# Two decoder layers with expert lookup: queries of later blocks and embedding products moved behind V row 7 of a head, scores behind row 10, two square roots ahead of copies

## The chip, the cores and the metric

The kernel runs on one core of a Trainium2 chip. The metric is the device time of one execution in microseconds (us); less is better. Engines are named TensorE (PE), VectorE (DVE), ScalarE (ACT), GpSimd (POOL) and SyncE (SP). Each works through its own instructions in order and waits on semaphores for the others. A DMA that SP or POOL issues is carried out by the core's DMA engines.

## The reference, cut to what matters

```python
for i in range(DEPTH):                       # 2 layers, 512 tokens, width 1024
    mix = hybrid_mixer(x, ...)               # retention, dilated attention, mLSTM
    x1 = layer_norm(DN_ALPHA * x + mix, ...)
    y = peer(x1, peer_wq[i], peer_keys[i], peer_u[i], peer_v[i])
    e = sigmoid(x1 @ ple_wg[i] + ple_bg[i]) * (p[i] @ ple_wp[i])
    x = layer_norm(DN_ALPHA * x1 + y + e, ...)

def peer(x, wq, sub_keys, expert_u, expert_v):     # 8 heads, 16 rows for each token and head
    qry = (xf @ wq).reshape(T, 8, 2, 128)
    sc = einsum('thpc,hpnc->thpn', qry, sub_keys)  # scores against 2 x 128 keys
    ...                                            # top 16 of each half, top 16 of their sums: eidx
    g = softmax(top_s)
    a = gelu(einsum('td,tkd->tk', xb, expert_u[ib]))
    return einsum('tk,tkd->td', a * gb, expert_v[ib])
```

All is float32. For each token and head, 16 rows of `expert_u` and 16 rows of `expert_v` (1024 wide, out of 16384) are looked up.

## The kernel before

A layer has two parts. The mixer runs first, from a list of steps (`MIXER_STEPS`), and ends with the output product, the first norm and the queries of block 0's first heads. Then comes the expert lookup. It goes over 32 pairs n = (block b of 128 tokens, head h), h fastest, and in each pair over 16 rows k. The text writes U row (n, k) and V row (n, k) for the 128 gathered rows (one for each token of the block, 512 KB) of pair n and place k.

*GpSimd* issues the gathers, in order: U row (n + 1, k), V row (n, k), U row (n + 1, k + 1), and so on (`gather_u`, line 560, `gather_v`, line 569). U rows have eight buffers, V rows eight. A U row's gather waits until VectorE has used the row eight places earlier, a V row's until that V row has been used: by TensorE (`v_free`), or by VectorE (`v_added`) where `on_vector` says so. In pairs 2 to 7 these are rows 0, 4, 8 and 12, in the other pairs none (but for every second row of the last).

*VectorE* does `dot_products(n)`: for each k it waits for U row (n, k), multiplies it with the tokens and sums (line 1077), and then does a small step towards the choice of rows of later heads (`halves_step` in odd pairs, `pairs_step` in even ones). Behind dot 1 stands `weights(n - 1, 1)`, behind dot 9 `weights(n, 0)` (both line 1109), each of which waits for ScalarE's gelu of eight dots. Where row k - 3 of pair n - 1 is VectorE's, `add_row(n - 1, k - 3)` follows dot k (line 1126). `add_ple` of an embedding product stands behind dot `PLE_ROW` of the pair after it.

*ScalarE* goes through pair n in this order: `gelu(n, 0)`, `diagonals(n, 0)`, `gelu(n, 1)`, `diagonals(n, 1)` (which turn weights into diagonal matrices for TensorE), then `copy_q` and `copy_s` of the pair's query and scores, or the sigmoid of its embedding product, then in even pairs `choice(n + 2)` and `choice(n + 3)` (exponentials, with a table load), and then `gelu(n + 1, 0)`.

*TensorE* does at the head of pair n what `pair_steps(n)` lists, and then for each V row the product with its diagonal, two halves of 512 columns (line 1627). In the list stand, in pair 1, the queries and scores of block 0's heads 4 to 7 and the transposes of the first norm's blocks 1 to 3; in pairs 2 to 9 (`REST_AT`) the query of head n - 2 for the 384 tokens of blocks 1 to 3, (h, 1), with line 1433, and its scores, with line 1454, which wait for ScalarE's `copy_q`; in pairs 16 to 19 and 21 to 24 (`PLE_AT`) one of eight embedding products (lines 1588 to 1592):

```python
for step, i in pair_steps(n):
    ...
for k in range(TOPK):
    ...                                   # wait for the diagonals and for V row (n, k)
    for m in range(2):
        ins = e.matmul(bank[m][:, :], diag[:, k, :], vrow[i % VR][:, m * 512:(m + 1) * 512], ...)
    ins.then_inc(v_free, 1)
```

*SyncE* loads the query weights of a head (1 MB, two buffers) as soon as the query two places earlier is done.

In pair 1 VectorE also does the first norm of blocks 2 and 3 (`LN1_AT`: behind dots 1 and 4). Each of them waits for ScalarE's square root (lines 787 and 869).

Of the kernel before, what the change touches and what calls it, by code (L numbers as in the profile page):

```python
# [35 lines left out]
NB = SEQ // P  # L36
# [29 lines left out]
VHALF = (NB * PH - 1) * TOPK  # L66
SR, RR, PC = 5, 6, D // 2
HALF = TOPK // 2
WEIGHT_ROW, VLAG, PLE_ROW = 1, 3, 5


MIXER_STEPS = (
# [25 lines left out]
REST_AT = {n + (3 if FIRST == 6 else 2): n for n in range(FIRST)}  # L98
PLE_AT = {16: 0, 17: 1, 18: 2, 19: 3, 21: 4, 22: 5, 23: 6, 24: 7}
# [96 lines left out]
def build(nc, a, out):  # L196
    turns = bank_turns()
    keep_w, mixer_w = a["keep"].shape[1], a["mixer"].shape[1]
    with ExitStack() as ctx:
# [203 lines left out]
        def end_layer(e, layer, lead=False):  # L403

            e.sem_inc(arrived, 1)
            if lead:
                e.wait_ge(arrived, 5)
                e.sem_clear(layer_range)
                e.sem_inc(layer_done, 1)
            e.wait_ge(layer_done, layer + 1)  # L410
            e.sem_inc(passed, 1)
# [181 lines left out]
        def _(e):  # L593
            e.wait_ge(keep_in, 16)
            for l in range(DEPTH):
# [35 lines left out]
                def copy_q(i):  # L631

                    h, g = i
                    if before(i) is not None:
                        e.wait_ge(*work_done("s", before(i)))
                    if g == 0:
                        src = work_read(e, "q", i)[:, 0:2 * P].rearrange("p (x t) -> p x t", x=2)
                        e.copy(qT_first, src).then_inc(work_freed("q", i), 1)
                    else:
                        w = SPANS[g][1] - SPANS[g][0]  # L640
                        for s in range(2):
                            e.copy(qT[:, s, 0:w], work_read(e, "q", i, s)[:, 0:w]).then_inc(work_freed("q", i, s), 1)
                    e.drain()
                    e.sem_inc(q_copied, 1)

                def copy_s(i):

                    h, g = i
                    if g == 0:
                        if h >= SR:  # L650
                            e.wait_ge(chosen_rows, h - SR + 1)
                        src = work_read(e, "s", i)[:, 0:2 * NKEYS].rearrange("p (x n) -> p x n", x=2)
                        e.copy(sc_first[:, h % SR], src).then_inc(work_freed("s", i), 1)
                    elif g == 1:
                        for s in range(2):
                            src = work_read(e, "s", i, s)[:, 0:3 * NKEYS].rearrange("p (b n) -> p b n", b=3)
                            e.copy(sc_rest[:, :, h, s, :], src).then_inc(work_freed("s", i, s), 1)
                    else:
                        if h >= SR:
                            e.wait_ge(chosen_rows, h - SR + 1)  # L660
                        for s in range(2):
                            src = work_read(e, "s", i, s).rearrange("p (b n) -> p b n", b=NB)
                            e.copy(sc_first[:, h % SR, s, :], src[:, 0, :])
                            e.copy(sc_rest[:, :, h, s, :], src[:, 1:NB, :]).then_inc(work_freed("s", i, s), 1)
                    e.drain()
                    e.sem_inc(s_copied, 1)
# [112 lines left out]
                for n in range(PAIRS):  # L779
                    steps = pair_steps(n)  # L780
                    if n == 1:
                        for b in range(2, NB):
                            if b == NB - 1:
                                copy_q((4, 0))
                                copy_s((4, 0))
                            e.wait_ge(var_ready, 3 + b)
                            e.sqrt(rstd[:, 0:1], rstd[:, 0:1]).then_inc(std_ready, 1)
                    for step, i in steps:
                        if step == "x1":
                            for m in range(2):  # L790
                                src = work_read(e, "x1", i, m).rearrange("p (k t) -> p k t", k=4)
                                e.copy(xT[:, 4 * m:4 * m + 4, i * P:(i + 1) * P], src).then_inc(work_freed("x1", i, m), 1)
                            e.drain()
                            e.sem_inc(x1T_ready, 1)
                        elif step == "q" and i[1] != 1 and i != (4, 0):
                            copy_q(i)
                        elif step == "s" and i[1] != 1 and i != (4, 0):
                            copy_s(i)
                    if n > 0:
                        gelu(n, 0)  # L800
                    diagonals(n, 0)
                    if n > 0:
                        gelu(n, 1)
                    if n % PH == PH - 1 and n + 1 < PAIRS:
                        copy_x(n // PH + 1)
                    if n in LN_AT:
                        e.wait_ge(var_ready, 3 + NB + LN_AT[n])
                        e.sqrt(rstd[:, 0:1], rstd[:, 0:1]).then_inc(std_ready, 1)
                    diagonals(n, 1)
                    for step, i in steps:  # L810
                        if step == "q" and i[1] == 1:
                            copy_q(i)
                        elif step == "s" and i[1] == 1:
                            copy_s(i)
                        elif step == "ple":
                            if i > 0:
                                e.wait_ge(ple_added, i)
                            src = work_read(e, "ple", i, 0)
                            e.activation(ple_s, src[:, :], ACT.Sigmoid).then_inc(work_freed("ple", i, 0), 1)
                            e.drain()  # L820
                            e.sem_inc(ple_gate, 1)
                    if n % 2 == 0 and n + 2 < PAIRS:
                        choice(n + 2)
                        choice(n + 3)
# [568 lines left out]
        def _(e):  # L1393
# [26 lines left out]
            for l in range(DEPTH):  # L1420
# [157 lines left out]
                def embedding(u):  # L1578

                    c, b = divmod(u, NB)  # L1580
                    if b == 0:
                        e.wait_ge(ple_wg_in, 16 * (c + 1))
                        e.wait_ge(ple_wp_in, 16 * (c + 1))
                    if u == 0:
                        e.wait_ge(pT_in, 32)
                    ps = work_fill(e, "ple", u, 0)
                    for k in range(KT):
                        e.matmul(ps[:, :], xT[:, k, b * P:(b + 1) * P], wg[:, k, :], start=(k == 0), stop=False)  # L1588
                    e.matmul(ps[:, :], ones[0:1, :], bg[0:1, c * PC:(c + 1) * PC], start=False, stop=True).then_inc(work_filled("ple", u, 0), 1)
                    ps = work_fill(e, "ple", u, 1)  # L1590
                    for k in range(2):
                        ins = e.matmul(ps[:, :], pT[:, k, b * P:(b + 1) * P], wp[:, k, :], start=(k == 0), stop=(k == 1))  # L1592
                    ins.then_inc(work_filled("ple", u, 1), 1)
# [10 lines left out]
                for n in range(PAIRS):  # L1604
                    for step, i in pair_steps(n):
                        if step == "x1":
                            x1_transposes(i)
                        elif step == "q":
                            if i[1] != 0:
                                e.wait_ge(x1T_ready, NB)  # L1610
                            query(i)
                        elif step == "s":
                            score(i)
                        elif step == "ple":
                            embedding(i)
                    b, h = divmod(n, PH)
                    if h == 0 and b >= 1:
                        e.wait_ge(y_added, b)
                    for k in range(TOPK):
                        i = n * TOPK + k  # L1620
                        if k % HALF == 0:
                            e.wait_ge(diag_ready, tensor_rows(i + HALF))
                        if on_vector(i):
                            continue
                        e.wait_ge(v_in[i % VR], (l * (PAIRS * TOPK // VR) + i // VR + 1) * 16)
                        for m in range(2):
                            ins = e.matmul(bank[m][:, :], diag[:, k, :], vrow[i % VR][:, m * 512:(m + 1) * 512], start=(h == 0 and k == 0), stop=(h == PH - 1 and k == (TOPK - 2 if b == NB - 1 else TOPK - 1)))  # L1627
                        ins.then_inc(v_free, 1)
                end_layer(e, l)


# [38 lines left out]
```

## Time and profile before

| | us |
|---|---|
| median of 3 runs (lowest to highest) | 3446.77 (3446.35 to 3449.32) |
| the profiled execution, its time | 3447.63 |
| the profiled execution, its span | 3445.8 |
| TensorE busy (products) | 2920.6, 85% |
| VectorE busy | 2160.6, 63% |
| GpSimd busy | 1983.9, 58% |
| ScalarE busy | 688.7, 20% |
| V row products, line 1627 | 1867.2 in 3840 instructions |
| gathers, 1073.87 MB | 78.9% of 16 DMA engines' span |

Shares are of the span, from one profiled execution. Each engine's busy time is an average over stages with different limits: the mixer of a layer takes roughly the first 310 us of its half, the lookup the rest.

### The profile page before, as it was taken

How to read it: one execution, taken by the hardware profiler on the slowest of the kernel's cores; microseconds unless marked ns; L12 is line 12 of the kernel's file. 1: busy time of each engine (PE TensorE's matmuls, PEld its weight loads, DVE VectorE, ACT ScalarE, POOL GpSimd, SP SyncE). 2: the span in 40 equal slices, each digit the busy share in tenths (PEclk: the TensorE clock that was granted, in tenths of full speed). 3: DMA queues.
4: the chain of work that ended last, by engine and by line, in shares of the span. 5: the costliest groups of instructions: out<-in, count | busy, mean ns of one | idle time of the engine just before them, and what ended most of it. 6: DMA issues, size and time to landing. Idle time of an engine off the chain costs nothing.

```text
span 3445.8 us, 26089 instructions
## 1 busy us (share of the span) xinstructions
PE 2920.6 (85%) x7696; PEld 1287.8 (37%) x7696; DVE 2160.6 (63%) x5012; ACT 688.7 (20%) x1722; POOL 1983.9 (58%) x2100
## 2 busy tenths in 40 slices
PE   8999888888778989877799998888887789798776
PEld 4555533343223323322245554333432233233222
DVE  1436777776666767775514367777766676676754
ACT  1231211111112212121112312111211122121210
POOL 0002476667776767777500135766677767677775
PEclk9999999999999999999999999999999999999999
DMA  4215999999999999999832069999999999999998
GB/s 142 75 49 186 345 407 404 405 398 408 407 409 406 406 407 400 407 409 409 336 135 73 32 212 353 406 405 405 396 409 407 410 402 408 404 403 405 409 409 333
DMA packets 360801, 1174.43 MB, mean 341 GB/s; under 512 B 36946, under 2 KB 75986, under 8 KB 360404
## 3 DMA queue, kind: packets, MB, share of 16 engines
q0 software_dynamic: 294912, 1073.87, 78.9%
q1 hardware_dynamic: 63284, 98.59, 8.2%
q8 instruction: 61, 1.00, 0.1%
q10 hardware_dynamic: 2464, 0.31, 0.1%
q14 instruction: 80, 0.66, 0.0%
HBM read 1170.54 MB, written 2.10 MB: 340 GB/s over the span
## 4 chain that ended last, share of the span: by engine, by line
PE 39%; DMA 32%; POOL 17%; issue 7%; DVE 4%; ACT 1%; DVEq 0%; ACTq 0%; SPq 0%; POOLq 0%
DMA arena<-in_peer_v,rows 22%; PE bank L1627 12%; POOL arena L569 9%; DMA arena<-in_peer_u,rows 8%; POOL arena L560 8%; PE bank L1433 5%; PE bank L1406 5%; PE yv L1406 4%; PE bank L1588 3%; PE yv L1564 2%; DVE arena L1077 2%; PE yv L1484 1%; PE bank L1564 1%; PE bank L1592 1%; DMA arena<-in_w_in 1%
## 5 line engine op out<-in xcount | busy, mean ns | idle before, releaser
L1627 PE MATMUL bank<-arena 128*128 128x512 f32 x3840 | 1867.2, 624 | 454.1 <-DMA arena<-in_peer_v,rows 436.9
L1077 DVE CUSTOM_DVE_ANT_0 arena<-arena,xps 128x1024 f32<-128x1024 f32 x1024 | 1245.9, 1219 | 757.7 <-DMA arena<-in_peer_u,rows 744.5
L1627 PEld LDWEIGHTS bank<-arena 128*128 128x128 f32 x3840 | 696.2, 194 | 1608.5 <-DMA arena<-in_peer_v,rows 811.4
L569 POOL DMA_INDIRECT arena<-in_peer_v,rows x1024 | 974.4, 952 | 470.3 <-issue 241.2
L560 POOL DMA_INDIRECT arena<-in_peer_u,rows x1024 | 972.2, 949 | 455.1 <-issue 276.6
L622 ACT ACTIVATE arena<-keep,arena 128x128 f32<-128x128 f32 x960 | 294.4, 388 | 698.7 <-DVE arena L1109 688.4
L610 ACT ACTIVATE arena<-arena 128x8 f32<-128x8 f32 x128 | 27.0, 211 | 1301.5 <-DVE arena L1077 1301.5
L1433 PE MATMUL bank<-xT,arena 128*128 128x128 f32 (+1 forms) x1024 | 227.8, 381 | 1.9 <-ACTq L762 1.5
L1406 PE MATMUL bank<-arena,xT 128*128 128x512 f32 (+1 forms) x448 | 190.1, 581 | 6.3 <-DMA arena<-in_w_in 4.2
L1433 PEld LDWEIGHTS bank<-xT,arena 128*128 128x128 f32 x1024 | 156.0, 191 | 75.7 <-issue 9.6
L1406 PE MATMUL yv<-arena,xT 128*128 128x512 f32 (+1 forms) x320 | 133.5, 572 | 0.0
L1406 PEld LDWEIGHTS bank<-arena,xT 128*128 128x128 f32 x448 | 85.9, 195 | 101.7 <-issue 92.7
L546 POOL TENSOR_TENSOR arena<-arena,normg 128x256 f32<-128x256 f32 x8 | 5.8, 724 | 191.0 <-ACTq L734 191.0
L1588 PE MATMUL bank<-arena,xT 128*128 128x512 f32 x256 | 112.5, 592 | 0.0
L1406 PEld LDWEIGHTS yv<-arena,xT 128*128 128x128 f32 x320 | 61.2, 196 | 62.9 <-issue 61.2
L1077 DVE DVE_READ_ACCUMULATOR2_ANT arena<- 128x1 f32 x1024 | 84.2, 82 | 0.0
L542 POOL MEMSET arena<- 128x3 f32 x8 | 0.4, 100 | 142.5 <-PE xps L1502 142.5
L1588 PEld LDWEIGHTS bank<-arena,xT 128*128 128x128 f32 x256 | 48.6, 190 | 61.2 <-issue 61.2
L1564 PE MATMUL yv<-arena,xT 128*128 128x512 f32 x160 | 69.6, 592 | 0.0
L537 POOL TENSOR_TENSOR arena<-arena 128x512 f32<-128x512 f32 x8 | 10.1, 1263 | 95.4 <-DVEq L1163 95.4
L1126 DVE SCALAR_TENSOR_TENSOR yv<-arena,yv 128x1024 f32<-128x1024 f32 x46 | 58.9, 1280 | 1.3
L610 ACT ACT_TABLE_LOAD x42 | 53.9, 1283 | 1.5
(288 smaller groups left out, 1908.4 us busy)
## 6 DMA issues: line engine op xcount, KB each, us to landing
arena<-in_peer_wq SPq DMA_DIRECT2D x32, 1024.0 KB, 15.4
arena<-in_w_in SPq DMA_DIRECT2D x12, 2048.0 KB, 8.1
arena<-in_peer_u,rows POOLq DMA_INDIRECT x1024, 11.2
arena<-in_peer_v,rows POOLq DMA_INDIRECT x1024, 11.2
arena<-in_w_out SPq DMA_DIRECT2D x4, 2048.0 KB, 8.1
arena<-in_ple_wg SPq DMA_DIRECT2D x4, 2048.0 KB, 20.4
arena<-in_mixer SPq DMA_DIRECT2D x2, 2112.0 KB, 19.7
ln<-in_ln SPq DMA_DIRECT2D x8, 512.0 KB, 7.8
```

Source lines behind the costliest of these rows:

```text
L560: e.indirect_dma_start(urow[i % UR], None, a["peer_u"], bass.IndirectOffsetOnAxis(ap=rows[:, n % RR, k:k + 1], axis=0)).then_inc(u_in[i % ...
L569: e.indirect_dma_start(vrow[i % VR], None, a["peer_v"], bass.IndirectOffsetOnAxis(ap=rows[:, n % RR, k:k + 1], axis=0)).then_inc(v_in[i % ...
L610: e.activation(act_d[:, lo:hi], dots[:, n % 2, lo:hi], ACT.Gelu).then_inc(gelu_done, 1)
L622: e.activation(diag[:, k, :], ident, ACT.Copy, scale=wgt[:, n % 2, k:k + 1]).then_inc(diag_ready, 1)
L1077: e.tensor_tensor_reduce(r, r, xps[:, :], 1.0, 0.0, ALU.mult, ALU.add, dots[:, n % 2, k:k + 1]).then_inc(u_free, 1)
L1126: e.scalar_tensor_tensor(yv[:, :], vrow[i % VR], w, yv[:, :], ALU.mult, ALU.add).then_inc(v_added, 1)
L1406: ins = e.matmul(ps[:, 0:w], xT[:, k, i * P:(i + 1) * P], wt[:, k, :], start=(k == 0), stop=(k == KT - 1))
L1433: ins = e.matmul(ps[:, at:at + hi - lo], wq[m % 2][:, k, n * P:(n + 1) * P], xT[:, k, lo:hi], start=(k == 0), stop=(k == KT - 1))
L1484: ins = e.matmul(ps[:, :], wt[:, k, i * P:(i + 1) * P], xT[:, k, :], start=(k == 0), stop=(k == KT - 1))
L1564: ins = e.matmul(ps[:, :], xT[:, k, b * P:(b + 1) * P], wt[:, k % 4, side * 512:(side + 1) * 512], start=(k == 0), stop=(k == KT - 1))
L1588: e.matmul(ps[:, :], xT[:, k, b * P:(b + 1) * P], wg[:, k, :], start=(k == 0), stop=False)
L1627: ins = e.matmul(bank[m][:, :], diag[:, k, :], vrow[i % VR][:, m * 512:(m + 1) * 512], start=(h == 0 and k == 0), stop=(h == PH - 1 and k ...
```

## The change

The query and the scores of (h, 1) no longer stand at the head of pairs 2 to 9 on TensorE: the query stands behind the product of V row 7 (`MID_ROW`), the scores behind that of row 10 (`S_ROW`). An embedding product stands behind V row 7 of its pair instead of at its head, and VectorE's `add_ple` behind dot 10 of the next pair instead of dot 5. On ScalarE, in pair 1, the square roots of the first norm's blocks 2 and 3 both stand ahead of the copies of query and scores (4, 0); before, these copies stood between the two. The order of all other instructions stays.

```diff
-WEIGHT_ROW, VLAG, PLE_ROW = 1, 3, 5
+WEIGHT_ROW, VLAG, PLE_ROW = 1, 3, 10
+MID_ROW, S_ROW = 7, 10
...
                         for b in range(2, NB):
-                            if b == NB - 1:
-                                copy_q((4, 0))
-                                copy_s((4, 0))
                             e.wait_ge(var_ready, 3 + b)
                             e.sqrt(rstd[:, 0:1], rstd[:, 0:1]).then_inc(std_ready, 1)
...
-                        elif step == "q" and i[1] != 1 and i != (4, 0):
+                        elif step == "q" and i[1] != 1:
                             copy_q(i)
-                        elif step == "s" and i[1] != 1 and i != (4, 0):
+                        elif step == "s" and i[1] != 1:
                             copy_s(i)
...
-                        elif step == "q":
+                        elif step == "q" and i[1] != 1:
                             if i[1] != 0:
                                 e.wait_ge(x1T_ready, NB)
                             query(i)
-                        elif step == "s":
+                        elif step == "s" and i[1] != 1:
                             score(i)
-                        elif step == "ple":
-                            embedding(i)
...
                         ins.then_inc(v_free, 1)
+                        if k == MID_ROW and n in REST_AT:
+                            e.wait_ge(x1T_ready, NB)
+                            query((REST_AT[n], 1))
+                        elif k == S_ROW and n in REST_AT:
+                            score((REST_AT[n], 1))
+                        elif k == MID_ROW and n in PLE_AT:
+                            embedding(PLE_AT[n])
```

## Rows read from the trace of the kernel before

**Rows 1.** The page: the span in 40 slices, GB/s that the DMA engines moved in each.

```profile
GB/s 142 75 49 186 345 407 404 405 398 408 407 409 406 406 407 400 407 409 409 336 135 73 32 212 353 406 405 405 396 409 407 410 402 408 404 403 405 409 409 333
```

**Rows 2.** Stretches of layer 1: busy us of each engine, granted clock, DMA share, GB/s.

```profile
640.00:720.00 80.00, 64.43 (x166) 30.21 (x164) 57.63 (x125) 16.51 (x45) 52.76 (x57) 0.91 1.03 404
740.00:750.00 10.00, 10.00 (x26) 4.50 (x25) 6.95 (x20) 3.97 (x9) 6.00 (x7) 1.00 0.95 349
```

**Rows 3.** The chain that ended last, 490 to 600: start us, us, what.

```profile
505.27 10.33 PE bank L1433 x32
...
516.20 1.60 PE bank L1454 x12
...
549.63 10.33 PE bank L1433 x32
```

**Rows 4.** ScalarE (ACT) in order of time, 500 to 600: start, us, line, operation, idle before.

```profile
510.53 0.48 ACT L642 COPY arena<-bank 128x384 f32<-128x384 f32 x1 [0.87 <-PE bank L1433]
...
517.84 0.48 ACT L657 COPY arena<-bank 128x384 f32<-128x384 f32 x1 [0.19 <-PE bank L1454]
523.01 0.21 ACT L610 ACTIVATE arena<-arena 128x8 f32<-128x8 f32 x1 [4.69 <-DVE arena L1077]
...
562.20 0.48 ACT L657 COPY arena<-bank 128x384 f32<-128x384 f32 x1 [0.19 <-PE bank L1454]
...
564.77 1.28 ACT L610 ACT_TABLE_LOAD   x1
```

**Rows 5.** VectorE (DVE) in order of time, 500 to 600.

```profile
530.16 0.23 DVE L1109 SCALAR_TENSOR_TENSOR arena<-arena 128x8 f32<-128x8 f32 x1
...
537.27 1.28 DVE L1126 SCALAR_TENSOR_TENSOR yv<-arena,yv 128x1024 f32<-128x1024 f32 x1
```

**Rows 6.** The page's costliest groups and the lines view: busy us, mean ns, idle before.

```profile
L1077 DVE CUSTOM_DVE_ANT_0 arena<-arena,xps 128x1024 f32<-128x1024 f32 x1024 | 1245.9, 1219 | 757.7 <-DMA arena<-in_peer_u,rows 744.5
...
L1051 DVE TENSOR_TENSOR arena<-arena,keep 128x1024 f32<-128x1024 f32 x28 | 34.3, 1225 | 1.0
...
L1002 DVE TENSOR_TENSOR arena<-arena 128x512 f32<-128x512 f32 x28 | 19.4, 692 | 1.0
```

**Rows 7.** GpSimd (POOL) in order of time, 500 to 600.

```profile
512.72 0.94 POOL L569 DMA_INDIRECT arena<-in_peer_v,rows  x1 [0.30 <-issue]
...
519.80 0.94 POOL L569 DMA_INDIRECT arena<-in_peer_v,rows  x1 [2.42 <-PE bank L1627]
...
538.83 0.94 POOL L569 DMA_INDIRECT arena<-in_peer_v,rows  x1 [0.66 <-DVE yv L1126]
```

**Rows 8.** DMA issues: page's whole span, then issues of 430 to 435, then of 460 to 470.

```profile
arena<-in_peer_v,rows POOLq DMA_INDIRECT x1024, 11.2
...
arena<-in_peer_v,rows POOLq DMA_INDIRECT x3, 6.9
...
arena<-in_peer_v,rows POOLq DMA_INDIRECT x5, 7.9
```

**Rows 9.** TensorE (PE) in order of time, 500 to 600.

```profile
517.64 10.46 PE L1627 MATMUL bank<-arena 128*128 128x512 f32 x24
...
541.27 8.36 PE L1627 MATMUL bank<-arena 128*128 128x512 f32 x12 [3.12 <-DMA arena<-in_peer_v,rows]
```

**Rows 10.** Waits of the whole span (us, times, longest); then chain and ACT rows of pair 1.

```profile
DVE arena L1109 <- ACT arena L610: 21.9, 4, 11.0
...
DVE rstd L869 <- ACT rstd L787: 16.7, 2, 9.0
...
391.48 6.37 DMA arena<-in_peer_wq
...
413.68 0.21 ACT L610 ACTIVATE arena<-arena 128x8 f32<-128x8 f32 x1
```

**Rows 11.** PE and ACT in order of time, 1060 to 1180 (embedding products).

```profile
1067.76 7.03 PE L1588 MATMUL bank<-arena,xT 128*128 128x512 f32 x16
...
1086.34 0.21 ACT L610 ACTIVATE arena<-arena 128x8 f32<-128x8 f32 x1 [5.90 <-DVE arena L1077]
```

## The prediction

> **What bounds the kernel now.** I read the slices of the page first. From the sixth slice of a layer to its last but one the DMA engines move 395 to 410 GB/s [rows 1]: the gathers of U and V rows are the bound, and what the other engines do costs time only where it makes the gathers late. The stretches say the same of the pairs with queries: a DMA share of 1.03 at 404 GB/s while TensorE is busy 64 of 80 us [rows 2]. The reader is to see how little is left to win there: the one stretch of 10 us in which the gathers thin out stands at 349 GB/s, so (409 - 349)/409 x 10 = 1.5 us are lost in it.
>
> The chain of waits then runs through TensorE: the query of pair 3 starts at 505.27, that of pair 4 at 549.63 [rows 3], a period of 44.4 us. This is no sign that TensorE is the bound. The query stands at the head of the pair, the V rows wait behind it in their eight buffers, and TensorE has caught up before the next head (it waits 3.12 us for a V row at 541.27 [rows 9]).
>
> What matters for the change is ScalarE's order, which the diff leaves alone. After the second half of a pair's diagonals it copies the query, then the scores, then (even pairs) takes two heads' exponentials, and only then comes `gelu(n + 1, 0)`. Now the copies of pair 3 start at 510.53 and end at 517.84 + 0.48 = 518.3, and the gelu at 523.01 has waited 4.69 us for VectorE [rows 4]: the copies lie in a gap. VectorE needs that gelu in `weights(n + 1, 0)`, behind its dot 9 (530.16 for pair 4 [rows 5]).
>
> **Query and scores: removed and moved.** No instruction goes or is added. The query (10.33 us) moves from the head of pair n behind V row 7, the scores (1.60) behind row 10 [rows 3]. Taken away is the wait of the V rows behind the query. POOL feels it as 2.42 us at 519.80 [rows 7], but its gathers land 11.2 us after their issue in the median [rows 8], so something is always in flight; I count as gain only the 1.5 us a layer above.
>
> Added is a wait. V row (n, 7) is gathered right behind U row (n + 1, 7), so TensorE reaches the query when VectorE is at dot 7 of pair n + 1, two dots before it needs `gelu(n + 1, 0)`. ScalarE stands in `copy_q`, then in `copy_s` until row 10 and the scores are through; VectorE stands in `weights(n + 1, 0)`. Queued behind it on VectorE are dots 10 and 11 and `add_row(n, 8)`, since in pairs 2 to 7 row 8 is one of VectorE's; and POOL's gather of V row (n + 1, 0) needs that buffer. POOL is in order, so all gathers stand. There is no slack at this gate: POOL already waits 0.66 us there for `add_row` (538.83 [rows 7]).
>
> From the issue of V row (n, 7) to that gate, each step once:
> - landing: 6.9 us in a queue that has just refilled, 7.9 before pair 2's query, 11.2 in a full one [rows 8]. I take 6.9, since the queue has run dry by then.
> - row 7: 10.46 us for 6 rows is 1.7 [rows 9]; with the query 12.1. Rows 9 and 10: 3.4.
> - scores to the last copy: 516.20 to 518.3, 2.1 [rows 3, 4].
> - even pairs only: from the end of the copies (562.20 + 0.48) over the exponentials to the end of the gelu's table load (564.77 + 1.28), 3.4 [rows 4].
> - gelu 0.21 and weights 0.23 [rows 4, 5], 0.5 with the hand-overs.
> - two dots of 1.22, their steps of the next heads (0.69 when VectorE's pair is odd, 2 x 1.23 when even) and `add_row`, 1.28 [rows 5, 6]: 4.4 behind an even pair, 6.2 behind an odd one.
>
> Sums: even 6.9 + 12.1 + 3.4 + 2.1 + 3.4 + 0.5 + 4.4 = 32.8; odd 31.2. Now the same way takes 538.83 - 512.72 = 26.1 us [rows 7]. From the gate to the issue of the next V row 7 are 14 gathers of 0.94 + 0.30 [rows 7], 17.4 us, so a pair takes 50.2 (even) or 48.6 us (odd) against 44.4.
>
> Pair by pair, POOL falls behind: pair 2 lands in 7.9, so 33.8 - 26.1 = 7.7; pairs 3 to 7 add 4.2, 5.8, 4.2, 5.8, 4.2. From pair 8 no V row is VectorE's; the first gather held is U row (10, 2), behind dot 10 of pair 9, three gathers on from the old gate (29.8 now). There the way is 6.9 + 12.1 + 5.1 (three rows) + 2.1 + 3.4 + 0.5 + 1.2 = 31.3, so 1.5 more; pair 9, without exponentials, adds nothing. In all 33.4 us a layer. Of this 11.2 - 6.9 = 4.3 comes out of what was in flight, and the 1.5 of the old dip goes away: 27.6 a layer, 55 in two layers. POOL's 1.24 us for a gather is little below the 1.28 that 512 KB take at 409 GB/s, so later stages give nothing back.
>
> The Trainium skill (ScalarE: Activation LUTs, What ACT_TABLE_LOAD costs) gives a switch of tables 2.66 us with its drain; the row shows 1.28. By the page each even pair would take two times 1.38 more, in all 4 x 2 x 2.8 = 22 us, and the sum would be 77 instead of 55; I stay with the row.
>
> **Embedding products.** They move behind V row 7 of pairs 16 to 24, and `add_ple` from dot 5 to dot 10. Here, too, ScalarE (sigmoid) stands until they are through, but only for the first bank, 7.03 us of eight products [rows 11] and the bias. Now the gelu has 5.90 us of slack behind the sigmoid [rows 11]. Afterwards from landing: row 1.7, products about 8, two table loads of 1.3, even pairs 2 more for exponentials, weights and a dot 2: some 14 to 16 us. The first gather that this holds is U row (n + 2, 2), 21 gathers or 26.0 us behind the issue of V row (n, 7). With 11.2 us to landing the way is 25 to 27, with 6.9 it is 21 to 23. So the cover is what is in flight, it gives up at most 1 to 2 us, and I cost the move at nothing; were the cover gone, each of the 16 products would cost up to 1.5 us, 24 in all.
>
> **The square roots.** VectorE waits 9.0 and 7.7 us (16.7 in two layers [rows 10]) for the third norm's root, which stands behind the copies of query (4, 0). Moved ahead, that wait goes to zero, and dots 5 to 8 of pair 1 come 9 us sooner. What is late next is right behind: `weights(1, 0)` waits 11.0 us (21.9 in all over four waits) for `gelu(1, 0)` [rows 10], which ends at 413.68 behind the four queries and the transposes, and neither moves. So the wait there grows by what the other shrinks: gain nothing. Five gathers move forward into the stretch in which the weights of query 6 load alone (issued 391.48, 6.37 us [rows 10]); TensorE needs them just then. At full sharing that is late by 1 MB of gathers, 2.5 us, at best by nothing: I take 1 us a layer.
>
> **Sum.** 55 + 2 = 57 us. The profiled execution took 3447.63 (span 3445.8 and 1.8 around it), 0.9 above the median of the runs, so 3446.8 + 57 = **3504**. A difference of 0.2%, 7 us, is about what a measurement here tells from no change.
>
> **Rivals.**
> *The rings hide it.* Eight U buffers are eight dots, and with the V rows beside them 16 x 1.28 = 20 us of gathers, more than VectorE's stall. That is 18.1 us from V row 7's landing to the weights (21.5 in even pairs) less the 6 us that VectorE needs for dots 8 and 9 anyway: 12 to 15 us. For it: the U side alone would hold. Against it: the V side, with POOL already waiting at 538.83 for `add_row`. Then only the dips go: 3447 - 3 = 3444, no change. It decides if POOL can pass V row (n + 1, 0).
> *Faster.* The root's 16.7 us are a true gain and the rings hide the rest: 3447 - 17 - 3 = 3427. For it: the wait is VectorE's, and the U gathers hang on its dots. Against it: the 11.0 us wait right behind. It decides if the wait for `gelu(1, 0)` does not grow.
> *Slower by far.* TensorE idles some 7 us in each pair while POOL stands (32.8 - 26.1), and the query then runs at the lower of the clock's two levels, 1.2 instead of 2.4 GHz. Rows after an idle stretch are slow now: 12 products take 8.36 us at 541.27 instead of half of 10.46 [rows 9], with the mean granted clock at 0.91 in this stretch [rows 2]. Against it: five rows stand between the idle stretch and the query. At half speed a query takes 10.3 more, seven times a layer: 3504 + 145 = about 3650. The Trainium skill (TensorE: Matmul & The Clock Gate, Part 1) makes half speed the state that idleness brings, released by activity; by that rule, too, the rows ahead of the query should pay first.
>
> **How the numbers follow.** Forecast 0.68, hidden 0.11, faster 0.13, far slower 0.08. The forecast's own range: the landing may be 1.5 longer with a query's weights beside it (6 x 1.5 x 2 = 18 more), the embedding cover may go (24 more), and the gate may bind in half of the pairs only (28 less): 3475 to 3545. With the hidden case the range is 3444 to 3545. Chances: faster 0.13, within 0.2% 0.11, slower 0.76.
>
> **What would show it.** Right: VectorE's wait at line 1109 for the gelu grows from 21.9 us to some 12 to 15 us in each of 16 pairs, POOL's wait for `add_row` or the dots to near 10 us a pair, query starts stand 48 to 50 us apart, and the GB/s of the sixth to ninth slices fall to about 365 (404 x 44.4 / 49.4). Wrong: GB/s unchanged in these slices, or a short wait at line 1109 (then ScalarE gets the copies earlier than I think), or the time of pair 1 shrinking by the root's wait.

## The result

The changed kernel takes 3538.9 us (median of 5 runs, 3533.7 to 3541.1) beside 3446.4 for the kernel before in the same rounds: 1.0264 times as long, 95% interval 1.0250 to 1.0278, or 92.5 us more. The forecast was 3504 with a range of 3475 to 3545, from 3444 with the hidden case. The profiled execution's span is 3539.3.

The page's slices after (GB/s) are those of [rows 1] with two dents:

```profile
GB/s 151 82 26 227 316 372 352 383 349 371 407 409 410 409 407 400 407 409 405 347 138 72 29 245 317 369 355 364 365 377 407 409 409 409 407 403 407 408 404 341
```

The sixth to tenth slices stand at 349 to 383 instead of 398 to 408, and so do those of layer 2; these are pairs 2 to 9. From the eleventh slice on, where the embedding products lie, the rate is what it was.

The chain of waits of the changed kernel, from 561 to 612 in layer 1 (start us, us, what), answers to [rows 3]:

```profile
573.64 6.83 DMA arena<-in_peer_v,rows
580.51 7.10 PE bank L1623 x12
587.61 10.32 PE bank L1431 x32
597.93 3.43 PE bank L1623 x8
601.37 1.35 PE bank L1452 x12
602.74 0.48 ACT arena L658
603.32 1.28 ACT L605
...
605.33 1.28 ACT L611
606.62 0.22 ACT arena L611
606.87 0.23 DVE arena L1107
...
610.24 1.29 DVE yv L1124
611.53 0.26 issue
611.79 0.94 POOL arena L570
```

It is the way of the forecast, step by step: V row (4, 5) lands, TensorE does it and the two rows behind it up to (4, 7), the query (line 1431 now), two V rows and the scores; ScalarE copies, loads the table of the exponentials and that of the gelu; VectorE takes the weights (line 1107), two dots and `add_row` (line 1124); and only then does GpSimd issue the next gather. VectorE, TensorE and GpSimd in order of time show the same from the side of those who wait (start, us, line, idle before and what ended it; these answer to [rows 5, 7, 9]):

```profile
554.47 0.23 DVE L1107 SCALAR_TENSOR_TENSOR arena<-arena 128x8 f32<-128x8 f32 x1 [13.80 <-ACT arena L611]
...
606.87 0.23 DVE L1107 SCALAR_TENSOR_TENSOR arena<-arena 128x8 f32<-128x8 f32 x1 [15.46 <-ACT arena L611]
```

```profile
561.18 0.94 POOL L570 DMA_INDIRECT arena<-in_peer_v,rows  x1 [10.64 <-DVE yv L1124]
...
611.79 0.94 POOL L570 DMA_INDIRECT arena<-in_peer_v,rows  x1 [11.06 <-DVE yv L1124]
```

```profile
538.34 10.48 PE L1431 MATMUL bank<-xT,arena 128*128 128x384 f32 x32
...
587.45 10.48 PE L1431 MATMUL bank<-xT,arena 128*128 128x384 f32 x32
...
637.76 10.48 PE L1431 MATMUL bank<-xT,arena 128*128 128x384 f32 x32
```

VectorE stands 13.8 us (odd pair 3) and 15.5 us (even pair 4) for the gelu, GpSimd 10.6 and 11.1 us for the buffer of V row (n, 8). Queries start 49.1 and 50.3 us apart instead of 44.4. The waits of the whole span (us, times, longest):

```profile
DVE arena L1107 <- ACT arena L611: 414.1, 36, 19.6
```

These were 21.9 us in four waits [rows 10].

### The profile page after: what moved, and what is told of

It reads as the page before. It is cut to its first block, busy times and chain, and to the rows that moved or that the text cites. A ratio compares the mean times of both kernels' runs of the same rounds, so it can differ in the third digit from the quotient of the medians.

```text
span 3539.3 us, 26089 instructions
## 1 busy us (share of the span) xinstructions
PE 2929.5 (83%) x7696; PEld 1298.6 (37%) x7696; DVE 2138.6 (60%) x5012; ACT 690.3 (20%) x1722; POOL 1987.1 (56%) x2100
## 4 chain that ended last, share of the span: by engine, by line
PE 43%; DMA 27%; POOL 13%; DVE 8%; issue 6%; ACT 2%; DVEq 1%; ACTq 0%; SPq 0%; POOLq 0%
DMA arena<-in_peer_v,rows 22%; PE bank L1623 15%; POOL arena L570 7%; POOL arena L561 6%; PE bank L1431 6%; PE bank L1404 5%; DVE arena L1075 4%; DMA arena<-in_peer_u,rows 4%; PE yv L1404 4%; PE bank L1586 3%; PE yv L1562 2%; PE yv L1482 1%; PE bank L1562 1%; PE bank L1590 1%; DMA arena<-in_w_in 1%
## 5 line engine op out<-in xcount | busy, mean ns | idle before, releaser
L1107 DVE SCALAR_TENSOR_TENSOR arena<-arena 128x8 f32<-128x8 f32 x128 | 28.3, 221 | 416.6 <-ACT arena L611 414.1
L1431 PE MATMUL bank<-xT,arena 128*128 128x128 f32 (+1 forms) x1024 | 232.2, 387 | 11.7 <-DMA arena<-in_peer_wq 10.2
L1431 PEld LDWEIGHTS bank<-xT,arena 128*128 128x128 f32 x1024 | 160.3, 197 | 85.7 <-DMA arena<-in_peer_wq 10.6
L643 ACT COPY arena<-bank 128x384 f32<-128x384 f32 x32 | 15.3, 479 | 380.5 <-PE bank L1431 380.5
```

The lines of the kernel that those rows point to most:

```text
L1107: e.scalar_tensor_tensor(wgt[:, n % 2, lo:hi], act_d[:, lo:hi], grec[:, 0:1], gexp[:, b, lo:hi], ALU.mult, ALU.mult).then_inc(wgt_ready, 1)
L1431: ins = e.matmul(ps[:, at:at + hi - lo], wq[m % 2][:, k, n * P:(n + 1) * P], xT[:, k, lo:hi], start=(k == 0), stop=(k == KT - 1))
```

## The experiments

Each has its own runs of the kernel before beside it, with medians of 3445 to 3447; ratios are to these.

**The three parts of the change, each alone.** First the square roots:

```diff
-                            if b == NB - 1:
-                                copy_q((4, 0))
-                                copy_s((4, 0))
                             e.wait_ge(var_ready, 3 + b)
...
```

> The kernel before with only the square roots moved ahead of the copies. Theory A (the root's wait only moves to the gelu of pair 1, and the U gathers that come sooner delay the weights of query 6 by some 6 us a layer): 3459, with a wait of TensorE of about 5 us for these weights and a wait of VectorE for the gelu of pair 1 of about 19 us. Theory B (the 16.7 us of waits for the roots are a gain): 3430. Theory C (nothing but a moved wait): 3446.

It took 3460.0 us, ratio 1.0044 (1.0030 to 1.0058), 15 us more (10 to 20 by the interval; in the trace the gathers behind pair 1 are 6.5 us later in layer 1 and 5.0 more in layer 2). TensorE in pair 1 of layer 1 (in order of time) shows where:

```profile
395.54 0.71 PE L1445 MATMUL bank<-arena 128*128 128x128 f32 x4 [0.55 <-ACTq L643]
402.44 5.64 PE L1430 MATMUL bank<-xT,arena 128*128 128x128 f32 x32 [6.19 <-DMA arena<-in_peer_wq]
```

Query 6 waits 6.19 us for its weights, and then takes 5.64 us where its three fellows take 3.7. The two loads issued between 389 and 397 land after 12.6 us in the median; the one in [rows 10] took 6.37. VectorE's wait for the gelu of pair 1 is 20.2 us, as long as the two waits of 9.0 and 11.0 in [rows 10] together. This is what theory A expected.

The embedding products alone:

```diff
-WEIGHT_ROW, VLAG, PLE_ROW = 1, 3, 5
+WEIGHT_ROW, VLAG, PLE_ROW = 1, 3, 10
...
-                        elif step == "ple":
-                            embedding(i)
...
                         ins.then_inc(v_free, 1)
+                        if k == MID_ROW and n in PLE_AT:
+                            embedding(PLE_AT[n])
```

> The kernel before with only the embedding products behind V row 7 and their addition behind dot 10. Theory A (VectorE's wait for the gelu, some 8 to 10 us a product, is covered by gathers in flight): 3440 to 3452. Theory B (this wait holds the gathers as it does in the pairs with queries): 3460 or more.

3445.2 us, ratio 1.0002 (0.9993 to 1.0012): no difference. The waits are there all the same, as the waits between 1060 and 1450 show:

```profile
DVE arena L1110 <- ACT arena L611: 70.6, 8, 10.0
```

Eight waits of up to 10 us a layer cost nothing that can be measured. Against the kernel before, and counted from pair 16 on, VectorE's first dots of pairs 18 to 26 come up to 5 us late, and from pair 27 that delay is gone.

The queries and scores alone:

```diff
+MID_ROW, S_ROW = 7, 10
...
-                        elif step == "q":
+                        elif step == "q" and i[1] != 1:
...
-                        elif step == "s":
+                        elif step == "s" and i[1] != 1:
...
                         ins.then_inc(v_free, 1)
+                        if k == MID_ROW and n in REST_AT:
+                            e.wait_ge(x1T_ready, NB)
+                            query((REST_AT[n], 1))
+                        elif k == S_ROW and n in REST_AT:
+                            score((REST_AT[n], 1))
```

> The kernel before with only the queries behind V row 7 and the scores behind row 10 in pairs 2 to 9. Theory A (VectorE waits for the gelu that ScalarE does behind the copies, and GpSimd's gathers stand at V row (n + 1, 0)): about 3526, some 40 us a layer. Theory B (the cost is in the square roots or the embedding products): 3446 to 3460.

3527.3 us, ratio 1.0230 (1.0213 to 1.0248): 80 us. The three parts add up to 15 + 0 + 80 = 95, beside 92.5 for the whole. GpSimd's gates of this kernel, in order of time:

```profile
555.87 0.94 POOL L570 DMA_INDIRECT arena<-in_peer_v,rows  x1 [9.78 <-DVE yv L1127]
...
606.39 0.94 POOL L570 DMA_INDIRECT arena<-in_peer_v,rows  x1 [11.08 <-DVE yv L1127]
...
655.40 0.94 POOL L570 DMA_INDIRECT arena<-in_peer_v,rows  x1 [9.58 <-DVE yv L1127]
...
707.82 0.94 POOL L570 DMA_INDIRECT arena<-in_peer_v,rows  x1 [12.96 <-DVE yv L1127]
...
757.01 0.94 POOL L570 DMA_INDIRECT arena<-in_peer_v,rows  x1 [9.76 <-DVE yv L1127]
```

**The square roots undone in the changed kernel** (copies of (4, 0) back between the roots).

> The changed kernel with the copies of query and scores (4, 0) back between the square roots. Theory A (the roots cost some 6 us a layer by the late weights): 3527, 12 less than the changed kernel. Theory B (the roots are a gain in the changed kernel): 3545 or more. Theory C (they make no difference there): 3539.

3520.6 us, ratio 1.0218 (1.0204 to 1.0232). That is 18 less than the changed kernel, or 16 by the two ratios, each to its own runs of the kernel before; the intervals do not tell this from the 15 that the roots cost alone, nor from theory A's 12. Theories B and C fall.

**Is it the gathers that meet the weights?** The roots moved, but the gathers held:

```diff
                 for k in range(UR, TOPK):
+                    if k == 13:
+                        e.wait_ge(*work_done("s", (5, 0)))
                     gather_u(1, k)
```

> The square roots moved ahead of the copies, and U row (1, 13) and what GpSimd issues behind it held until the scores of head 5 are done, so that the weights of query 6 load alone again. Theory A (the roots cost only by the gathers that meet these weights): 3446, within 4 of the kernel before. Theory B (the roots cost by something else, such as the order of ScalarE's copies): as long as with the roots alone, about 3459.

3446.7 us, ratio 0.9998 (0.9989 to 1.0007). TensorE in pair 1 waits no more:

```profile
397.87 0.71 PE L1447 MATMUL bank<-arena 128*128 128x128 f32 x4 [0.55 <-ACTq L645]
398.42 3.74 PE L1432 MATMUL bank<-xT,arena 128*128 128x128 f32 x32
```

Holding gathers back makes the kernel 13 us faster than the roots alone. The load of query weights issued between 389 and 397 lands in 5.6 us, and VectorE's wait for the gelu is 12.0 us. The roots' place in ScalarE's order costs nothing by itself.

**Is it the wait for the gelu?** Queries and scores as in the changed kernel, and ScalarE's order changed:

```diff
-                    if n > 0:
+                    if n > 0 and n - 1 not in REST_AT:
                         gelu(n, 0)
                     diagonals(n, 0)
...
                     diagonals(n, 1)
+                    if n in REST_AT:
+                        gelu(n + 1, 0)
                     for step, i in steps:
```

> Queries and scores moved as in the changed kernel, but in pairs 2 to 9 ScalarE does the gelu of the next pair's first eight rows ahead of the copies of query and scores; nothing else differs from the kernel before. Theory A (the cost is VectorE's wait for that gelu): 3438 to 3450, no wait for the gelu of more than 1 us in pairs 3 to 10. Theory B (the query between V rows 7 and 9 holds the V rows' buffers and so the gathers, whatever ScalarE does): about 3526.

3446.6 us, ratio 1.0002 (0.9993 to 1.0011): the 80 us are gone, with the query still between V rows 7 and 9. Between 470 and 900 no wait of VectorE for the gelu is listed, and in 640 to 720 the gathers run at the rate of [rows 2] again, 406 GB/s, where the changed kernel has 345 (busy us by engine, clock, DMA share, GB/s):

```profile
640.00:720.00 80.00, 68.99 (x174) 33.39 (x175) 59.04 (x126) 15.46 (x43) 53.67 (x58) 0.88 1.03 406
```

**How the cost hangs on the row.** Only the two constants differ from the queries alone: `MID_ROW, S_ROW = 2, 5`, then `5, 7`, then `9, 11`.

> Queries behind V row 2 and scores behind row 5 in place of 7 and 10, ScalarE's order as before. Theory A (the way from the issue of the V row ahead of the query to the gate, 31 to 34 us, is the same, but the gate stands five pairs of gathers, 12.4 us, later than for row 7, at 38.5): no gathers held, 3440 to 3452. Theory B (any query between the V rows of a pair costs the same): about 3526.

> As with the queries alone, but the query behind V row 5 and the scores behind row 7. Theory A: the way is 31 to 33 us and the gate stands at 31.1, so nearly nothing is left, 3446 to 3465. Theory B (a fixed cost of a query between V rows): 3527, and as the query behind row 2 cost nothing, something between at the most.

> As with the queries alone, but the query behind V row 9 and the scores behind row 11. Theory A (the way from the issue of the V row ahead of the query to the gate stays, the gate stands two pairs of gathers, 5 us, nearer): 5 us more a pair in some 7 to 8 pairs of a layer, so about 3600. Theory B (a fixed cost of a query between V rows): as with the queries alone, 3527.

| query behind row, scores behind row | us | ratio (95%) |
|---|---|---|
| 2, 5 | 3447.4 | 1.0002 (0.9993 to 1.0011) |
| 5, 7 | 3461.5 | 1.0052 (1.0034 to 1.0071) |
| 7, 10 | 3527.3 | 1.0230 (1.0213 to 1.0248) |
| 9, 11 | 3606.3 | 1.0466 (1.0448 to 1.0483) |

From 7 to 9 the cost rises by 79 us, from 2 to 5 by 14: not a fixed price, but a way that is longer or shorter than the distance to the gate. The longest wait of GpSimd that is listed behind `add_row` at that gate (470 to 900) is 7.2 us with row 5:

```profile
POOL arena L570 <- DVE yv L1127: 30.7, 5, 7.2
```

and 18.5 with row 9 (the first stall of the layer, 8.6 and 19.9 us, is listed as issue):

```profile
POOL arena L570 <- DVE yv L1127: 79.4, 5, 18.5
```

**Do the two V rows count?** The scores directly behind the query, behind row 7:

```diff
                             query((REST_AT[n], 1))
-                        elif k == S_ROW and n in REST_AT:
                             score((REST_AT[n], 1))
```

> As with the queries alone, but the scores directly behind the query behind V row 7. Theory A (the two V rows between query and scores, 3.4 us, are part of the way): 3.4 less in some 7 pairs of a layer, about 3480. Theory B (only the query's 10.3 us count, the rows lie beside ScalarE's copies): 3520 to 3530.

3478.9 us, ratio 1.0094 (1.0077 to 1.0111): 48 us less than with the scores behind row 10. What went from the way is two V rows, 3.4 us, in pairs 2 to 7 and three, 5.1 us, in pairs 8 and 9 (61 us in two layers if every pair counted in full). The rows beside ScalarE's copy of the query lie on the way.

**A version that might be faster than both:** all three products moved, the roots as before, `gelu(n + 1, 0)` ahead of the copies and of the sigmoid, and `PLE_ROW` 14.

> Queries, scores and embedding products moved as in the changed kernel, the square roots as in the kernel before, the gelu of the next pair's first eight rows ahead of the copies and the sigmoid, and the embedding's addition behind dot 14. Theory A: without the wait for the gelu only the rate of the gathers is left, 3436 to 3448, at best some 10 us less than the kernel before. Theory B (the wait moves to the addition of the embedding or to the V rows): 3460 or more.

3446.6 us, ratio 0.9998 (0.9989 to 1.0006). Without the new waits the moves of the three products are free, and they gain nothing: the gathers already ran at their rate, 404 GB/s in [rows 2].

## Why the prediction was right, and where its sizes were off

**The new wait** was right in place, in order and in length. The way from the issue of V row (3, 7) to the gate is 524.05 to 555.87 with the queries alone, 31.8 us (forecast 31.2), that of pair 4 573.25 to 606.39, 33.1 (forecast 32.8); VectorE's stall of 12 to 15 us came out as 12.5 to 17.2 us in the 16 pairs of the changed kernel. The gelu put first and the row of the query shift the cost as this way says. The signs named beforehand came too: query starts 49.1 to 50.6 us apart from pair 3 to pair 8 (forecast 48 to 50), and 364 GB/s in the mean of the sixth to ninth slices (forecast 365).

The time is inside the range by 6 us only, and that is in part luck: the range reached so high for a longer landing beside a query's weights and for the end of the embedding products' cover, and neither came. V rows (3, 7) to (7, 7) land in 6.8 to 7.7 us with the queries alone, where 6.9 was taken and 1.5 more allowed for, and the embedding products cost nothing. What the time holds instead stands below.

**The queries' term was too small:** 80 us instead of 55. In layer 1 of the kernel with the queries alone GpSimd's gathers of V rows (3, 0) to (8, 0) are 11.3, 17.0, 23.5, 27.0, 34.6 and 38.9 us later than before; the forecast had 7.7, 11.9, 17.7, 21.9, 27.7, 31.9. Half of the 7.0 us between the last two was there at the first stall: 1.4 us from ahead of pair 2, and a way of 36.1 us instead of 33.8 (landing 8.5 instead of 7.9, and 1.6 us in which GpSimd waits behind `add_row` for nothing that the profile shows). The rest is 0.7 us in each later pair: gates 50.1 apart in the mean, forecast 49.2. Most of this is pair 6, whose way is 35.0 us: V row (6, 7) lands in 7.7, and TensorE reaches the query 3.0 us behind that landing instead of 1.7, since V rows 5 to 7 take 8.26 us behind a wait of 3.88 (granted clock 0.50 in 675.4 to 679.5), where three rows took 5.2 in [rows 9]. The sum has no term for that.

Then pairs 8 and 9 should have added 1.5, and added 3.2 (42.1 at U row (12, 0)): I took 44.4 as the old period there too, but in the kernel before the last query followed the one before it in 41.8 (the last query weights had landed at 710.6, ahead of both; that this is the reason is not shown). And of the 5.8 that I took off, for gathers in flight and for the old dip, 0.7 came: the delay settles at 41.4, for GpSimd and for VectorE's dots alike. This is the largest of the four misses: 3.6 at the first stall, 3.4 in pairs 3 to 7, 1.7 in pairs 8 and 9 and 5.1 here are the 13.8 us between 27.6 and 41.4. The credit set 6.9 us to landing against 11.2, but 11.2 is the median of the whole span and not that of these pairs: between 805 and 850, where the old pairs with queries end, the kernel before lands its V rows in 8.3 us, and with the queries alone those of 800 to 890 take 7.8. This fits a kernel before that had used up its own reserve there, so that little was left to come out of it; no run tests it.

**The square roots' term was the wrong one:** 15 us instead of 2. That the wait only moves to the gelu was right; that was the case against the rival in which the roots are a gain, and it fell. But the price of the weights that load beside five gathers was bounded by 2.5 us a layer, from sharing the rate over the bytes that were left. The load took nearly twice its time, 11.3 us instead of 6.4, so TensorE waited 5.3 us for query 6 in the changed kernel (4.9 in layer 2; 6.2 with the roots alone). In the kernel before, the same gathers met the next two loads, which took 12.4 and 12.0 us; TensorE needs those weights only in pairs 2 and 3, and the price stayed off the path. And I left out what TensorE does after a wait. This is the changed kernel before, in and behind it (busy us by engine, granted clock, DMA share, GB/s):

```profile
390.00:396.00 6.00, 4.98 (x43) 4.59 (x41) 0.08 (x2) 1.12 (x3) 2.23 (x3) 1.00 0.97 332
396.00:402.00 6.00, 0.71 (x4) 0.52 (x4) 3.21 (x15) 0.37 (x1) 1.88 (x2) 0.79 1.06 371
402.00:408.00 6.00, 5.85 (x32) 5.66 (x32) 0.00 (x0) 0.00 (x0) 0.00 (x0) 0.64 0.69 252
```

In the stretch of the query the mean granted clock is 0.64, so for most of it the lower level of 1.2 GHz, after 0.71 us of work in 6: it takes 5.85 us instead of 3.8. The next gather, U row (2, 2), starts at 422.00 instead of 415.78, and all gathers behind it are 6 us late.

**The embedding products** cost nothing, as forecast, and as the reason given would have it: the stalls are there, and the dots' delay is made up from pair 27 on. One detail was off: the first gather held is a V row that waits for TensorE (8.5 us at 1102.5 in the kernel with these alone), not U row (n + 2, 2).

**The far slower rival**, queries at the lower clock, did not come: every query of pairs 2 to 9 takes 10.48 us, at a granted clock of 1.00, though the mean granted clock of the changed kernel is 0.83 in 560 to 640 and 0.87 in 640 to 720 (0.91 for the latter in [rows 2]):

```profile
560.00:640.00 80.00, 53.95 (x125) 24.65 (x124) 57.43 (x128) 11.40 (x31) 51.61 (x55) 0.83 0.92 350
640.00:720.00 80.00, 58.43 (x154) 28.28 (x152) 46.83 (x99) 14.52 (x38) 44.32 (x48) 0.87 0.91 345
```

It is the rows behind the idle stretch that pay, as its counter-argument had it: V rows 5 to 7 of pair 4 take 7.10 us behind a wait of 3.12. With the query behind row 9 it begins to come: two of 16 queries take 11.7 and 11.6 us, at 0.89 and 0.91. **The rings hide it** fell for the queries and held for the embedding products. **The table loads** cost 1.28 us each, and the exponentials and the gelu begin 0.01 us behind them (603.32, 605.33 and 606.62 in the chain above); pair 4's way is 1.3 us longer than pair 3's, beside 1.6 by the row's price. The longer sum, an estimate by the Trainium skill's 2.66 us a switch (ScalarE: Activation LUTs, What ACT_TABLE_LOAD costs), would make this 4.4 and is not what these rows show.

## What to carry to other kernels

Before moving work on one engine to a later place, read who copies its result and what stands behind that copy in the copier's order: here a gelu of eight dots a token, which another engine and then the bound queue waited for. Work out the way from the moved work round to the queue that is the bound, and compare it with how far that queue runs ahead; below that distance a move was free here (row 2), above it nearly each microsecond was paid in each turn (5 us from row 7 to row 9, 79 us in 16 turns). Where a wait is taken away, ask what starts sooner in its place, and what small load on the path it meets.

## What the runs showed of the hardware

A 1 MB load of query weights that took 5.4 to 6.4 us alone took 8.7 to 13.1 beside five gathers of 512 KB (two loads in pair 1 of each layer, in the changed kernel and with the roots alone), though these held only 2.6 MB in all; I had expected 2.5 us more at most. A stall of an engine that is 60% busy can be free (8 waits of up to 10 us a layer with the embedding products alone) or cost 4 to 8 us a pair (waits of 12.5 to 17.2 us with the queries). The gathers in flight differ with it: V rows land in 10.6 us in the median where the embedding products stand in the kernel before (1060 to 1450), and in 7.1 us in the pairs with queries of the kernel with these alone (510 to 800), where the queue has run dry.
